# RWKV chunk products on TensorE: 128x128 products of four heads, against 32x32 blocks of all heads side by side

## The chip, the cores and the metric

The kernel runs on one core of one Trainium2 chip. The metric is the device time of one execution in microseconds (us), lower is better; three runs were timed. One more execution was profiled, and all rows below are of that one. TensorE is PE in them, its loading of stationary operands PEld, VectorE DVE, ScalarE ACT, GpSimd POOL, and SPq is the queue from which SyncE starts transfers.

## The reference, cut to what matters

The program is a trunk of two layers: RWKV-7 time mixing, a mixture of experts, windowed attention, a second mixture of experts, each followed by a LayerNorm. The change is in the RWKV layer alone, with 272 tokens (16 learned ones and 256 given ones) and 16 heads of 64 channels. What must be computed there is a recurrence over tokens with one 64x64 state for each head:

```python
def _wkv7_step(S, inp):
    r_t, d_t, k_t, v_t, kk_t, a_t = inp
    sa = jnp.einsum('bhij,bhj->bhi', S, -kk_t)
    S = (S * d_t[:, :, None, :] + sa[..., None] * (kk_t * a_t)[:, :, None, :]
         + v_t[..., None] * k_t[:, :, None, :])
    y = jnp.einsum('bhij,bhj->bhi', S, r_t)
    return S, y
...
    _, y = lax.scan(_wkv7_step, jnp.zeros((B, H, N, N), F32), xs)
```

All of it is in 32-bit floats.

## The kernel before, in words

The recurrence is cut into chunks of 32 tokens (`CHUNK`), nine of them, the last with 16 tokens. Within a chunk the steps depend on each other through a strictly triangular 32x32 matrix for each head; its inverse is built by repeated squaring. Only then are the chunks joined, one after the other, through the state.

The tokens lie in three tiles (`TILES`): 128, 128 and 16 tokens. For a tile, TensorE first turns four channel-major arrays to token-major ones (`tr`, L1521). Then come the products of the 16 heads in four units of four heads, two units at a time ("a pair"). Each product is a 128x128 matmul for one head and all 128 tokens of the tile, and so holds the four 32x32 blocks of the tile's four chunks on its diagonal; the rest of it is multiplied by zero with a mask. In order: `ab`, `ba`, `ak`, `bb`, `bk` (L1558) cross two channel-major arrays; `x2`, `x2t`, `tt2`, `x4`, `x4t`, `tt3`, `x8`, `tt4` square and sum 16-token blocks (L1569); `td`, `f`, `tt5` (L1581, L1569) join two of them to 32; `g1` (L1587), `w12` (L1593, L1595) apply the inverse; `q1` (L1598), `q2` (L1604, L1605) give what each token reads. Last, for the tile, `m` and `kv` (L1624) give each chunk's own step of the state: these already are small products, 32 tokens by 64 channels, each at its own row group and column group of TensorE (`tile_position`).

`state(c)` (L1490, L1499) joins chunk c: `s_c` carries the state, `y_c` reads it, and DVE adds (L2272, L2275, L2278, L2282). A table, `STATE_AFTER`, sets after which product each state stands; states 4 to 7 lie between the products of the 16-token tile, state 8 behind them.

Results go through eight PSUM banks in turn; DVE takes out the crossed products with a mask (L2320) and adds the `tt` ones (L2342), ACT copies the others (L1979). The order on every engine is written out by hand (`rw_order`); `Steps` turns it into semaphore counts. After state 8, `mean` (L1632) begins the group norm, then the output projection, the LayerNorm and the mixture of experts. In that order nothing of the experts starts before the RWKV layer has ended.

Of the kernel before, what the change touches and what calls it, by code (L numbers as in the profile page):

```python
# [24 lines left out]
ALU = mybir.AluOpType  # L25
# [8 lines left out]
T = SEQ + META  # L34
P = 128
# [4 lines left out]
HD = 64  # L40
# [79 lines left out]
def hybrid_trunk(nc, I, out):  # L120
    with ExitStack() as ctx:
# [26 lines left out]
        lowoff = sb("lowoff", [P, P])  # L148
        before = sb("before", [P, P])
# [41 lines left out]
        few_packed = sem("few_packed")  # L191
        score_cleared = sem("score_cleared")
# [3 lines left out]

        def per_tile(steps):
            return [s for t in range(NT) for s in steps(t)]

        UNITS = 4  # L200
# [8 lines left out]
        def one_block(t):  # L209

            return TILES[t][1] <= HALF

        UNIT_STEPS = {
            "pe": ("ab", "ba", "ak", "bb", "bk", "x2", "x2t", "tt2", "x4", "x4t", "tt3", "x8", "tt4", "td", "f",
                   "tt5", "g1", "w12", "q1", "q2"),
            "dve": ("ab", "tt1", "ba", "off", "ak", "bb", "bk", "tt2", "tt3", "tt4", "tt5", "q1"),
            "act": ("x2", "x2t", "x4", "x4t", "x8", "td", "f", "g1", "w12", "q2")}

        def pairs_of(t):

            return 1 if one_block(t) else UNITS // 2

        STATE_AFTER = {"pe": {(1, 0, "x4t"): 0, (1, 0, "g1"): 1, (1, 1, "x4t"): 2, (1, 1, "g1"): 3,
# [9 lines left out]

        def rw_order(t, who):
            o = {"pe": [(f"tr{t}_", 8)], "act": [(f"tr{t}_", 8)], "dve": [(f"bt{t}", 1), (f"kt{t}", 1)]}[who]
            if one_block(t):
                o = [] if who == "dve" else [(f"tr{t}_", 1)]
            for pair in range(pairs_of(t)):
                for n in UNIT_STEPS[who]:
                    if not (one_block(t) and n in ("off", "td", "f", "tt5")):  # L240
                        o += [(f"{n}_{g}_{t}", 1) for g in (2 * pair, 2 * pair + 1)]
                    if (t, pair, n) in STATE_AFTER[who]:
                        o += state_order(STATE_AFTER[who][t, pair, n], who)

            live = len(carried(t))
            if live:
                o += {"pe": [(f"m_{t}", live), (f"kv_{t}", live)], "act": [(f"m_{t}", live)],
                      "dve": [(f"kv_{t}", live)]}[who]
            if t == NT - 1 and who != "act":
                o += state_order(NCH - 1, who)  # L250
            return o
# [3 lines left out]
        def ln_steps(t, halves=True):  # L255
# [7 lines left out]
                   + per_tile(lambda t: rw_order(t, "pe"))  # L263
# [4 lines left out]
                   + per_tile(lambda t: rw_order(t, "act"))  # L268
# [6 lines left out]
                   + per_tile(lambda t: rw_order(t, "dve"))  # L275
# [112 lines left out]
        slot_free[s] = rp.at(f"q2_1_{NT - 1}")  # L388
# [73 lines left out]
        tokV, tokZ = view(7 * 2176, KC, P), view(7 * 2176 + 1024, KC, P)  # L462
        W12 = view(21760, HEADS, 2 * HD)
        UX = 21760 + 2048
        def matrices(slots):
            return [v.rearrange("p (a b) -> p a b", a=4) for v in slots]
# [3 lines left out]
        in_h = [h[:, i // 2, 512 * (i % 2):512 * (i % 2) + 512] for i in range(6)]  # L470
        in_slot = [ring[:, scratch_slot, 512 * i:512 * i + 512] for i in range(3)]
        (X, XT, X2, X2T, OFF, TT, AK, BB, BK) = zip([view(UX + 512 * i, 4, P) for i in range(9)],
                                                    matrices(in_h + in_slot))
        GZ = (view(UX + 9 * 512, 4, HD),
              ring[:, scratch_slot, 3 * 512:3 * 512 + 4 * HD].rearrange("p (a b) -> p a b", a=4))
# [36 lines left out]
        def unit(arr, g, rows):  # L512

            return arr[rows].rearrange("p (a i r) m -> p a r i m", a=2, r=2)[:, g // 2, g % 2]

# [21 lines left out]
        def r_evac(nm, u):  # L537
            base = nm.split("_")[0]
            if base == "ba" and not one_block(int(nm[-1])):
                return rv.at(nm.replace("ba", "off"), u)  # L540
# [51 lines left out]
        def unit_heads(g):  # L592

            return [8 * (g // 2) + 2 * i + g % 2 for i in range(4)]
# [619 lines left out]
        def _(pool):  # L1214
# [58 lines left out]
            load_ln(I["ln_mix_g"][0], I["ln_mix_b"][0])  # L1273
            pool.wait_ge(*rv.at("bias"))
# [17 lines left out]
            pool.wait_ge(*rp.at(f"q2_1_{NT - 1}"))  # L1292
# [68 lines left out]
        def _(pe):  # L1361
# [117 lines left out]
            def state(c):  # L1479
# [15 lines left out]
                pe.wait_ge(*rv.at(f"q1_{2 * pairs_of(t) - 1}_{t}"))  # L1495
# [7 lines left out]
            for t, (r0, n) in enumerate(TILES):  # L1503
                cols = slice(r0, r0 + n)
                tail = one_block(t)
                if tail:
                    n = P
                    pe.wait_ge(few_packed, 5)
                    b = R(f"tr{t}_")
                    nc.tensor.transpose(b[:, 0:P], vP, ident[:, :])  # L1510
                    nc.tensor.transpose(b[:, P:2 * P], zP, ident[:, :]).then_inc(*rp.step(f"tr{t}_"))
                for j, (src, w) in enumerate(() if tail else ((btile, "bt"), (ktile, "kt"), (vT, None), (zT, None))):
                    if w:
                        pe.wait_ge(*rv.at(f"{w}{t}"))
                    for half in range(2):
                        u = 2 * j + half
                        b = R(f"tr{t}_", u)
                        for i in range(4):
                            c = 4 * half + i
                            a_in = src[:, c, 0:n] if w else src[:, c, cols]  # L1520
                            m = nc.tensor.transpose(b[0:n, P * i:P * i + P], a_in, ident[:, :])  # L1521
                        m.then_inc(*rp.step(f"tr{t}_", u))
                for pair in range(pairs_of(t)):
                    both = (2 * pair, 2 * pair + 1)

                    def N(x, g):
                        return f"{x}_{g}_{t}"

                    def four(name, f, ready=(), after=(), in_turns=False):


                        for w in after:
                            pe.wait_ge(*w)
                        for units in (both,) if in_turns else ((g,) for g in both):
                            banks = []
                            for g in units:
                                for steps, nm in ready:
                                    pe.wait_ge(*steps.at(N(nm, g)))
                                banks.append(R(N(name, g)))
                            per = 1 if tail else 4  # L1540
                            for i in range(per):
                                for g, b in zip(units, banks):
                                    m = f(g, i, g if tail else unit_heads(g)[i], b)
                                    if i == per - 1:
                                        m.then_inc(*rp.step(N(name, g)))
                        if (t, pair, name) in STATE_AFTER["pe"]:
                            state(STATE_AFTER["pe"][t, pair, name])

                    def ch(arr, hd):
                        whole, packed = arr  # L1550
                        return packed[hrows(hd), :] if tail else whole[hrows(hd), hd // 2, cols]

                    def token_rows(arr, hd):

                        return arr[:, 0, HD * hd:HD * hd + HD] if tail else arr[0:n, hd // 2, hrows(hd)]

                    def cross(lhs, rhs):
                        return lambda g, i, hd, b: mm_(b[0:n, P * i:P * i + n], ch(lhs, hd), ch(rhs, hd),  # L1558
                                                       start=True, stop=True)

                    of_b, of_k, of_z, of_r = (bT, bP), (kT, kP), (zT, zP), (rT, rP)
                    four("ab", cross(of_b, of_z), after=[rv.at("s0")], in_turns=True)
                    four("ba", cross(of_z, of_b), in_turns=True)
                    four("ak", cross(of_k, of_z), in_turns=True)
                    four("bb", cross(of_b, of_r), in_turns=True)
                    four("bk", cross(of_k, of_r), in_turns=True)

                    def sq(lhs, rhs):
# [331 lines left out]
        def _(act):  # L1900
# [52 lines left out]
            for t, (r0, n) in enumerate(TILES):  # L1953
                cols = slice(r0, r0 + n)
                if t == 0:
                    act.wait_ge(*rv.at("s0"))
# [712 lines left out]
```

## Time and profile before

| what | us |
|---|---|
| timed runs, median (lowest to highest) | 1739.49 (1734.62 to 1746.24) |
| the profiled execution's own time | 1735.73 |
| its span in the trace | 1734.00 |
| RWKV chunk stage, first `tr` to first `mean` | 161.46 to 364.45 = 202.99 |

Rows of a timeline or a chain begin with the start of the stretch in us from the span's start, and then its length in us. A matmul of 32-bit floats leaves two MATMUL records on PE and two LDWEIGHTS records on PEld; one such pair of records is called a pass here. A transpose leaves one. "x128" in a row of the trace thus counts passes, 64 matmuls. "Granted clock" (PEclk) is TensorE's clock as a share of 2.4 GHz: 0.50 is 1.2 GHz. Matmuls overlap, so how fast they follow each other is read from a stretch's length over its count, not from the mean of one.

### The profile page before, as it was taken

How to read it: one execution, taken by the hardware profiler on the slowest of the kernel's cores; microseconds unless marked ns; L12 is line 12 of the kernel's file. 1: busy time of each engine (PE TensorE's matmuls, PEld its weight loads, DVE VectorE, ACT ScalarE, POOL GpSimd, SP SyncE). 2: the span in 40 equal slices, each digit the busy share in tenths (PEclk: the TensorE clock that was granted, in tenths of full speed). 3: DMA queues.
4: the chain of work that ended last, by engine and by line, in shares of the span. 5: the costliest groups of instructions: out<-in, count | busy, mean ns of one | idle time of the engine just before them, and what ended most of it. 6: DMA issues, size and time to landing. Idle time of an engine off the chain costs nothing.

```text
span 1734.0 us, 31109 instructions
## 1 busy us (share of the span) xinstructions
PE 1514.4 (87%) x11472; PEld 1009.8 (58%) x11472; DVE 650.7 (38%) x1629; ACT 340.5 (20%) x782; POOL 327.1 (19%) x400
## 2 busy tenths in 40 slices
PE   6989979888899888888888889979988888888886
PEld 4777979865565555555555347556655555555542
DVE  5353435357233223322332532452333223323326
ACT  1612323221011111111111104311111111111110
POOL 5012000002122222222222130021222222222210
PEclk9999989889899999999999989979999999999998
DMA  6530000035899999999999791187999999999986
GB/s 190 169 107 25 2 2 2 2 100 202 323 397 415 416 415 414 416 416 415 415 415 417 276 301 54 50 351 296 412 414 415 415 415 415 415 415 414 416 335 237
DMA packets 139852, 508.03 MB, mean 293 GB/s; under 512 B 29273, under 2 KB 58273, under 8 KB 104188
## 3 DMA queue, kind: packets, MB, share of 16 engines
q1 hardware_dynamic: 103312, 456.49, 66.0%
q0 software_dynamic: 22288, 41.89, 6.8%
q10 hardware_dynamic: 14172, 8.54, 1.7%
q8 instruction: 56, 0.92, 0.2%
q14 instruction: 24, 0.20, 0.0%
HBM read 501.38 MB, written 36.90 MB: 310 GB/s over the span
## 4 chain that ended last, share of the span: by engine, by line
PE 48%; DMA 39%; DVE 7%; SPq 2%; issue 2%; ACT 1%; ACTq 0%; POOL 0%; POOLq 0%; DVEq 0%
DMA arena<-in_moe_w_up 36%; PE ps L774 11%; PE ps L1395 5%; PE ps L792 5%; PE ps L1569 5%; PE ps L755 2%; DMA arena<-routed 2%; SPq L835 2%; PE ps L762 2%; PE ps L1761 2%; PE ps L1863 2%; PE ps L1719 1%; PE ps L985 1%; PE ps L781 1%; PE ps L1647 1%
## 5 line engine op out<-in xcount | busy, mean ns | idle before, releaser
L774 PE MATMUL ps<-arena 128*64 128x256 f32 x2048 | 234.7, 381 | 62.5 <-DMA arena<-in_moe_w_up 62.5
L774 PE MATMUL ps<-ring,arena 128*64 128x256 f32 x2048 | 239.4, 387 | 55.8 <-DMA ring<-in_moe_w_up 40.8
L767 DVE COPY arena<-ps 128x512 f32<-128x512 f32 x128 | 88.6, 692 | 527.0 <-PE ps L762 527.0
L774 PEld LDWEIGHTS ps<-arena 128*64 128x64 f32 x2048 | 164.8, 137 | 156.2 <-issue 112.7
L774 PEld LDWEIGHTS ps<-ring,arena 128*64 128x64 f32 x2048 | 157.1, 139 | 161.3 <-issue 85.4
L811 POOL DMA_INDIRECT arena<-hrows,arena x128 | 129.9, 1015 | 601.8 <-DVE arena L807 594.0
L816 POOL DMA_INDIRECT routed<-arena x128 | 118.3, 924 | 242.2 <-DVE arena L933 170.5
L933 DVE TENSOR_SCALAR arena<-ps,arena 64x512 f32<-64x512 f32 x128 | 95.1, 743 | 162.2 <-PE ps L792 162.2
L887 ACT COPY arena<-ps 128x256 f32<-128x256 f32 x128 | 47.7, 373 | 551.0 <-PE ps L774 551.0
L897 ACT ACTIVATE arena<-ps,arena 64x512 f32<-64x512 f32 x128 | 87.6, 685 | 206.1 <-PE ps L792 206.1
L792 PE MATMUL ps<-ring,arena 128*64 128x512 f32 x512 | 124.0, 605 | 0.0
L792 PE MATMUL ps<-arena 128*64 128x512 f32 x512 | 123.5, 604 | 0.0
L755 PEld LDWEIGHTS ps<-arena 128*128 128x128 f32 (+1 forms) x768 | 106.5, 192 | 6.8 <-DVE arena L799 2.4
L755 PE MATMUL ps<-arena 128*128 (+2 forms) x768 | 106.7, 243 | 4.2 <-DVE arena L799 2.1
L762 PE MATMUL ps<-ident,arena 128*128 128x128 f32 x512 | 84.9, 289 | 8.7 <-DMA arena<-hrows,arena 8.7
L762 PEld LDWEIGHTS ps<-ident,arena 128*128 128x128 f32 x512 | 54.2, 142 | 57.4 <-issue 48.5
L1395 PE MATMUL ps<-arena,ring 128*128 128x272 f32 x256 | 62.3, 407 | 9.8 <-DVE arena L2178 5.4
L799 DVE SCALAR_TENSOR_TENSOR arena<-arena 128x384 f32<-128x384 f32 x128 | 69.1, 541 | 0.1
L891 ACT ACTIVATE arena<-ps 128x128 f32<-128x128 f32 x128 | 35.5, 278 | 152.4 <-PE ps L781 152.4
L1395 PEld LDWEIGHTS ps<-arena,ring 128*128 128x128 f32 x256 | 50.6, 198 | 21.3 <-DVE arena L2178 5.9
L792 PEld LDWEIGHTS ps<-arena 128*64 128x64 f32 x512 | 31.2, 136 | 48.1 <-issue 48.1
L792 PEld LDWEIGHTS ps<-ring,arena 128*64 128x64 f32 x512 | 31.1, 136 | 47.3 <-issue 47.3
(378 smaller groups left out, 1808.5 us busy)
## 6 DMA issues: line engine op xcount, KB each, us to landing
ring<-in_moe_w_gate SPq DMA_DIRECT2D x64, 1024.0 KB, 22.0
ring<-in_moe_w_up SPq DMA_DIRECT2D x64, 1024.0 KB
ring<-in_moe_w_down SPq DMA_DIRECT2D x64, 1024.0 KB
arena<-in_moe_w_gate SPq DMA_DIRECT2D x64, 1024.0 KB
arena<-in_moe_w_up SPq DMA_DIRECT2D x64, 1024.0 KB
arena<-in_moe_w_down SPq DMA_DIRECT2D x64, 1024.0 KB
arena<-routed SPq DMA_DIRECT2D x16, 1024.0 KB, 15.2
ring<-in_attn_w_qkv SPq DMA_DIRECT2D x6, 1024.0 KB, 11.9
```

Source lines behind the costliest of these rows:

```text
L755: mm = nc.tensor.matmul(dst[:, 0:3], hot[0:n, t, :], vals[0:n, t, :], start=(t == 0), stop=(t == NT - 1))
L762: mm = nc.tensor.transpose(dst[:, P * j:P * j + P], rows[:, P * j:P * j + P], ident[:, :])
L767: return nc.vector.tensor_copy(xgT.rearrange("p (r j) m -> p j r m", r=2), ps[:, bU, :].rearrange("p (j r m) -> p j r m", j=4, r=2))
L774: mm = nc.tensor.matmul(dst[SLOTS * j:SLOTS * j + SLOTS, 0:FF], xgT[:, k, :], slot_of(s + j)[:, FF * k:FF * k + FF], start=(k == 0), stop= ...
L792: mm = nc.tensor.matmul(dst[SLOTS * half:SLOTS * half + SLOTS, :], hid[:, j, :], slot_of(s)[:, D * j + 512 * half:D * j + 512 * half + 512 ...
L799: return nc.vector.scalar_tensor_tensor(out=hot, in0=iota_s[:, order, :].unsqueeze(1).to_broadcast([P, NT, 2 * SLOTS]), scalar=float(first ...
L811: return nc.gpsimd.indirect_dma_start(out=dst, out_offset=None, in_=hrows_d[l], in_offset=bass.IndirectOffsetOnAxis(ap=index, axis=0), bou ...
L816: return nc.gpsimd.indirect_dma_start(out=routed[l], out_offset=bass.IndirectOffsetOnAxis(ap=index, axis=0), in_=src, in_offset=None, boun ...
L897: nc.scalar.activation(ysc[q[1] % 4][:, 512:1024], ps[SLOTS:P, bY[q[1] % 2], :], ACT.Copy, scale=gate_s[q[1] % 8][SLOTS:P]).then_inc(L.y_a, 1)
L933: nc.vector.tensor_scalar(ysc[q[1] % 4][:, 0:512], ps[0:SLOTS, bY[q[1] % 2], :], gate_s[q[1] % 8][0:SLOTS], None, ALU.mult).then_inc(L.y_v, 1)
L1395: m = mm_(b[:, 0:T], slot3(s)[:, k, P * (c % 2):P * (c % 2) + P], xm[MIXBUF[mix]][:, k, :], start=(k == 0), stop=(k == KC - 1))
L1569: return lambda g, i, hd, b: mm_(b[0:n, P * i:P * i + n], lhs[g % 2][0:n, i, 0:n], rhs[g % 2][0:n, i, 0:n], start=True, stop=True)
```

## The change

The four 32x32 blocks on the diagonal of a product are now four matmuls of their own, 32 rows by 32 columns of TensorE, each with its own `tile_position`; the masked rest is not computed. All 16 heads go together, eight to a PSUM bank: even heads are one "side", odd heads the other. `m` and `kv` stay as they were. The 16-token tile (`FEW`) no longer has a pass of its own: its products stand behind those of the same name of tile 0. `g1` moves forward, behind `x2t`. States 1 to 3 stand among tile 1's products, states 4 to 8 behind all products. `td` becomes a matmul with the identity (two passes, where the transpose had one). POOL makes six 32-wide masks, `blocks`, near its beginning.

```diff
+            def cross(t, name, lhs, rhs):
+                banks = [R(f"{name}_{t}", side) for side in range(2)]
+                for pr in range(PAIRS):
+                    for r in range(4):
+                        cols = slice(P * t + CHUNK * r, P * t + CHUNK * r + CHUNK)
+                        for side, b in enumerate(banks):
+                            hr = hrows(side)
+                            m = mm_(b[block_rows(r), CHUNK * pr:CHUNK * pr + CHUNK], lhs[hr, pr, cols], rhs[hr, pr, cols],
+                                    start=True, stop=True, tile_position=(HD * side, CHUNK * r))
...
+            def by_block(t, name, lhs, rhs, *ready):
+                for side in range(2):
+                    for steps, nm in ready:
+                        pe.wait_ge(*steps.at(f"{nm}_{t}", side))
+                    b = R(f"{name}_{t}", side)
+                    for pr in range(PAIRS):
+                        for r in range(4):
+                            m = mm_(b[block_rows(r), CHUNK * pr:CHUNK * pr + CHUNK], lhs[block_rows(r), PAIRS * side + pr, :],
+                                    rhs[block_rows(r), PAIRS * side + pr, :], start=True, stop=True,
+                                    tile_position=(CHUNK * r, CHUNK * r))
+                    m.then_inc(*rp.step(f"{name}_{t}", side))
...
+            pe.wait_ge(few_packed, 5)
+            b = R("tr2_")
+            nc.tensor.transpose(b[:, 0:P], vP, ident[:, :])
+            nc.tensor.transpose(b[:, P:2 * P], zP, ident[:, :]).then_inc(*rp.step("tr2_"))
+            pe.wait_ge(blocks_made, 24)
+            for t in FULL:
+                turn_tokens(t)
...
+                cross(t, "ab", bT, zT)
+                if t == 0:
+                    few_mm("ab", by_head(bP), by_head(zP))
...
+                    b = R(f"g1_{t}", side)
+                    for pr in range(PAIRS):
+                        for r in range(4):
+                            m = mm_(b[block_rows(r), HD * pr:HD * pr + HD], AK[block_rows(r), PAIRS * side + pr, :],
+                                    tokV[block_rows(r), pr, hrows(side)], start=True, stop=True,
+                                    tile_position=(CHUNK * r, CHUNK * r))
...
+                for u in range(4):
...
+                    b = R(f"w12_{t}", u)
+                    for i in range(4):
+                        for r in range(4):
+                            m = mm_(b[block_rows(r), P * i:P * i + P], TT[block_rows(r), 4 * u + i, :],
+                                    ZG[block_rows(r), 4 * u + i, :], start=True, stop=True,
+                                    tile_position=(CHUNK * r, CHUNK * r))
...
+                pe.wait_ge(*ra.at(f"w12_{t}"))
...
+                for name, parts in (("q1", 1), ("q2", 2)):
+                    banks = [R(f"{name}_{t}", r) for r in range(4)]
...
+            for c in range(4, NCH):
+                state(c)
...
+            for i, m in enumerate((up16, low16, lowoff, up32, up32d, ident)):
+                for r in range(4):
+                    nc.gpsimd.tensor_copy(blocks[block_rows(r), i, :], m[block_rows(r), block_rows(r)])\
+                        .then_inc(blocks_made, 1)
+                    pool.wait_ge(blocks_made, 4 * i + r + 1)
             pool.wait_ge(*rv.at("bias"))
```

What stands on TensorE at the start of tile 0, before the change: the transposes, the crossed products of the first eight heads, then the squarings, four heads at a time (the two units lie in `arena` and `h`). A row's "x40" is 40 matmuls.

```order
L1521 MATMUL ps<-ident,arena 128x128 x32
L1558 MATMUL ps<-arena 128x128 x40
L1569 MATMUL ps<-arena 128x128 x4
L1569 MATMUL ps<-h 128x128 x4
L1569 MATMUL ps<-arena 128x128 x4
L1569 MATMUL ps<-h 128x128 x4
```

The same place after the change: all heads' blocks of one product, 64 matmuls, and behind them the two of the 16-token tile (L1537).

```order
L1564 MATMUL ps<-ident,arena 128x128
L1565 MATMUL ps<-ident,arena 128x128
L1559 MATMUL ps<-ident,arena 128x128 x32
L1513 MATMUL ps<-arena 32x32 x64
L1537 MATMUL ps<-arena 128x128 x2
L1513 MATMUL ps<-arena 32x32 x64
L1537 MATMUL ps<-arena 128x128 x2
```

A product of eight heads was eight matmuls, and one of sixteen is now 64: on TensorE the whole program goes from 3703 matmuls to 5687.

The end of tile 0 and the begin of tile 1 on TensorE, before:

```order
L1605 MATMUL ps<-ring,arena 64x128
L1624 MATMUL ps<-arena 64x64 x192
L1521 MATMUL ps<-ident,arena 128x128 x32
L1558 MATMUL ps<-arena 128x128 x40
```

And after, from `td` of tile 0 to the first crossed products of tile 1 (L1671 are `m` and `kv`, L1688 `q1` and `q2`):

```order
L1526 MATMUL ps<-blocks,arena 32x32 x64
L1526 MATMUL ps<-arena 32x32 x128
L1643 MATMUL ps<-ring,arena 32x128 x64
...
L1671 MATMUL ps<-arena 64x64 x192
L1688 MATMUL ps<-arena 64x32 x64
...
L1688 MATMUL ps<-arena 64x32 x128
...
L1559 MATMUL ps<-ident,arena 128x128 x32
L1513 MATMUL ps<-arena 32x32 x320
```

`m` and `kv` are the same 192 matmuls; what stood around them as matmuls of 128 columns is now more such small ones, and `q1` and `q2` come behind them, not ahead.

## Rows read from the trace of the kernel before

**Rows 1.** Busy time and count by engine in stretches, granted clock, DMA.

```profile
core 0: us, PE busy (x) PEld busy (x) DVE busy (x) ACT busy (x) POOL busy (x), PEclk, DMA share, GB/s
161.46:364.45 202.99, 180.97 (x2767) 174.02 (x2767) 91.71 (x171) 63.55 (x124) 0.00 (x0) 0.92 0.02 7
538.00:964.00 426.00, 367.22 (x2676) 227.88 (x2677) 125.97 (x350) 68.67 (x155) 97.57 (x101) 1.00 1.01 411
```

**Rows 2.** The chain that ended last, from 161 us on: start, length, what.

```profile
161.53 3.64 PE ps L1521 x32
...
170.73 14.59 PE ps L1569 x128
...
248.50 5.15 PE ps L1521 x32
...
280.67 1.08 PE ps L1490 x32
281.74 0.91 PE ps L1499 x32
...
343.90 1.90 PE ps L1490 x32
345.80 1.65 PE ps L1499 x32
...
364.45 5.45 PE ps L1632 x16
```

**Rows 3.** PE's timeline at `m` and `kv` of tile 0, then of tile 1.

```profile
235.56 2.13 PE L1624 MATMUL ps<-arena 32*64 32x64 f32 x165
238.91 1.58 PE L1624 MATMUL ps<-arena 32*64 32x64 f32 x128 [1.22 <-issue]
242.64 1.73 PE L1624 MATMUL ps<-arena 32*64 32x64 f32 x91 [2.15 <-issue]
...
330.56 2.92 PE L1624 MATMUL ps<-arena 32*64 32x64 f32 x240
335.92 1.88 PE L1624 MATMUL ps<-arena 32*64 32x64 f32 x128 [2.43 <-issue]
339.37 0.52 PE L1624 MATMUL ps<-arena 32*64 32x64 f32 x16 [1.57 <-issue]
```

**Rows 4.** DMA queue of instructions: packets, MB, share; 161.46:364.45, then 235.5:245.5.

```profile
q8 instruction: 23, 0.38, 0.8%
...
q8 instruction: 3, 0.05, 2.1%
```

**Rows 5.** Stretches as in Rows 1, short ones, for the granted clock.

```profile
241.00:250.00 9.00, 3.22 (x98) 3.04 (x98) 5.74 (x20) 0.34 (x1) 0.00 (x0) 0.51 0.01 2
337.00:347.00 10.00, 8.10 (x149) 6.89 (x138) 6.88 (x19) 0.43 (x2) 0.00 (x0) 0.50 0.01 3
```

**Rows 6.** Who PE waited for in 161.46:364.45: total us, times, longest.

```profile
PE ps L1624 <- issue: 7.4, 4, 2.4
PE ps L1598 <- ACT arena L1998: 4.6, 5, 1.0
```

**Rows 7.** DVE and ACT by form in 161:365: busy us, mean ns, idle before.

```profile
L2320 DVE TENSOR_TENSOR arena<-ps,up 128x512 f32<-128x512 f32 x8 | 5.5, 687 | 26.3 <-PE ps L1558 26.3
...
L1993 ACT COPY arena<-ps 128x256 f32<-128x256 f32 x4 | 1.5, 372 | 8.4 <-PE ps L1587 8.4
```

**Rows 8.** DVE's timeline in state 6: its first and last of four.

```profile
354.17 0.69 DVE L2272 TENSOR_TENSOR arena<-arena,small 128x512 f32<-128x512 f32 x1
...
356.29 0.41 DVE L2282 TENSOR_TENSOR arena<-arena,ps 128x256 f32<-128x256 f32 x1
```

**Rows 9.** POOL's timeline, 0 to 170 us: two of its rows.

```profile
60.42 0.53 POOL L1275 DMA_DIRECT2D biasd<-arena  x1 [32.94 <-DVE arena L2200]
...
148.72 1.24 POOL L1288 COPY arena<-arena 128x128 f32<-128x128 f32 x5
```

More of the change, by code:

```diff
@@ L207, in carried, with blocks_of, both_of @@
             return [c for c in chunk_ids(t) if c < NCH - 1]
[L209 to L223, printed above, removed]
[3 rows of a table removed]
+        FULL, FEW = (0, 1), 2
+        TOGETHER = ("g1", "w12", "q1", "q2")
+        def blocks_of(t, *steps):
+            if t != FEW:
+                return [(f"{n}_{t}", u) for n, u in steps]
+            return [s for n, _ in steps
+                    for s in ([(f"{n}_{FEW}", 1)] if n in TOGETHER else [(f"{n}_{g}_{FEW}", 1) for g in range(2)])]
+        def both_of(t, *steps):
+            return [s for step in steps for s in blocks_of(t, step) + (blocks_of(FEW, step) if t == 0 else [])]
         def state_order(c, who):
@@ L232, in state_order, with states @@
             return ([(f"sp_{c}", 2)] if on and c else []) + ([(f"s_{c}", 1)] if on else []) + [(f"y_{c}", 1)]
+        def states(t, who, *cs):
+            return [s for c in cs if t == 1 for s in state_order(c, who)]
         def rw_order(t, who):
[L235 to L243, printed above, removed]
@@ L538, in r_evac @@
             base = nm.split("_")[0]
-            if base == "ba" and not one_block(int(nm[-1])):
+            if base == "ba" and int(nm[-1]) != FEW:
                 return rv.at(nm.replace("ba", "off"), u)
@@ new lines, in few_mm, with by_head, of_head @@
+            def few_mm(name, lhs, rhs, *ready):
+                for g in range(2):
+                    for steps, nm in ready:
+                        pe.wait_ge(*steps.at(f"{nm}_{g}_{FEW}"))
+                    b = R(f"{name}_{g}_{FEW}")
+                    mm_(b[:, 0:rhs[g].shape[-1]], lhs[g], rhs[g], start=True, stop=True)\
+                        .then_inc(*rp.step(f"{name}_{g}_{FEW}"))
+            def by_head(packed):
+                return [packed[hrows(g), :] for g in range(2)]
+            def of_head(rows):
+                return [rows[:, HD * g:HD * g + HD] for g in range(2)]
@@ new lines, in _, with heads_out @@
+            b = got("tr2_")
+            nc.scalar.copy(fV, b[:, 0:P])
+            nc.scalar.copy(fZ, b[:, P:2 * P]).then_inc(*ra.step("tr2_"))
+            def heads_out(t, name, dst):
+                for side in range(2):
+                    b = got(f"{name}_{t}", side)
+                    nc.scalar.copy(dst[:, PAIRS * side:PAIRS * side + PAIRS, :],
+                                   b[:, 0:CHUNK * PAIRS].rearrange("p (i m) -> p i m", i=PAIRS))\
+                        .then_inc(*ra.step(f"{name}_{t}", side))
@@ new lines, in _ @@
+                        nc.scalar.copy(dst[:, 4 * half:4 * half + 4, :],
+                                       got(f"tr{t}_", u).rearrange("p (i m) -> p i m", i=4)).then_inc(*ra.step(f"tr{t}_", u))
+                for half in range(2):
+                    nc.scalar.copy(ZG[:, :, 0:HD].rearrange("p (a i) m -> p a i m", a=2)[:, :, 4 * half:4 * half + 4, :],
+                                   got(f"tr{t}_", 6 + half).rearrange("p (i a m) -> p a i m", i=4, a=2))\
+                        .then_inc(*ra.step(f"tr{t}_", 6 + half))
@@ new lines, in _ @@
+                heads_out(t, "x2", X2)
+                if t == 0:
+                    few_out("x2", fX2)
+                heads_out(t, "x2t", X2T)
+                if t == 0:
+                    few_out("x2t", fX2T)
+                for side in range(2):
+                    nc.scalar.copy(ZG[:, PAIRS * side:PAIRS * side + PAIRS, HD:P],
+                                   got(f"g1_{t}", side).rearrange("p (i m) -> p i m", i=PAIRS))\
+                        .then_inc(*ra.step(f"g1_{t}", side))
@@ L2007, in _ @@
+                heads_out(t, "f", X2T)
+                for u in range(4):
+                    nc.scalar.copy(W12[:, 4 * u:4 * u + 4, :], got(f"w12_{t}", u).rearrange("p (i m) -> p i m", i=4))\
+                        .then_inc(*ra.step(f"w12_{t}", u))
+                if t == 0:
+                    nc.scalar.copy(in_h[:, 2048:2304], got(f"w12_{FEW}")[:, 0:2 * P]).then_inc(*ra.step(f"w12_{FEW}"))
                 for j in range(len(carried(t))):
@@ L2358, in _ @@
+                if t == 0:
+                    V.tensor_tensor(rT[:, :, 2 * P:T], rT[:, :, 2 * P:T],
+                                    got(f"q1_{FEW}")[:, 0:P].rearrange("p (i m) -> p i m", i=KC), ALU.add)\
+                        .then_inc(*rv.step(f"q1_{FEW}"))
+                    state(0)
+            for c in range(4, NCH):
+                state(c)
             dve.wait_ge(*rv.at(f"y_{NCH - 1}"))
```

477 lines of the change are left out of this document (251 added, 226 removed), and 3 rows, old and new, of the table STATE_AFTER.

## The prediction

> **What bounds the kernel now.** I read the stretches first. The chunk stage takes 202.99 us; TensorE is busy in 180.97 of them, DVE in 91.71, ACT in 63.55, and no data is loaded to speak of [rows 1]. Then the chain of waits: it runs through the stage on TensorE alone, almost, and ends with `mean` at 364.45 [rows 2]. The experts, where the weight stream is the limit (the DMA is busy all the time, [rows 1]), start only after it. So a microsecond of this stage is a microsecond of the kernel, and the stage is TensorE's.
>
> What TensorE does there are passes of 128 columns, at 14.59/128 = 114 ns each [rows 2]. With 2767 passes in the stage that looks like easy prey: a 32x32 block needs a quarter of the columns and four or eight can lie side by side. The rows to look at are therefore those of the small passes that are there already, `m` and `kv`, 384 passes a tile, and they show something else. In a burst they follow each other in 1.58/128 = 12.3 ns. But the bursts break off: 165 passes, 1.22 us of nothing, 128 passes, 2.15 us of nothing, 91 passes; in the next tile 240, a hole of 2.43 us, 128, a hole of 1.57 us, 16 [rows 3]. The holes are put down to "issue": no semaphore, no other engine. They are 7.4 us in total, more than for any other wait of TensorE in the stage [rows 6]. Two bursts have exactly 128 passes, and a pass is two records, so 256 instructions. And there is a DMA queue for instructions: 23 packets, 0.38 MB, in the stage, 16.4 KB each [rows 4]. The stage has 2 x 2767 = 5534 records, 241 for each packet: one packet brings some 256 instructions, 128 passes. In the 10 us of `m` and `kv` three packets came, where the stage has one in 9 us on average. My reading: TensorE eats its instructions faster than they arrive. From one resumption to the next it took 242.64 - 238.91 = 3.73 us and 339.37 - 335.92 = 3.45 us, mean 3.59 us for 128 passes, 28 ns a pass, whatever the passes themselves would take.
>
> **The change part by part.** The order lists give the count: 1984 matmuls more, some 4000 passes, 31 packets. Counted, the stage after has 24 products of 64 matmuls a tile, 6144 passes in the two tiles; 66 transposes; 38 matmuls = 76 passes of the 16-token tile; 480 passes of the states (7 x 64 + 32). That is 6766, or 52.9 packets, against 2767.
>
> *Start.* The transposes still begin at 161.46. The two new ones ahead of them wait for POOL's packing, which the trace has done at 148.72 + 1.24 [rows 9]: nothing, with 11 us of cover. The masks put 24 small copies on POOL behind 27 us, where it then idles 32.94 us before the next step [rows 9]; a copy of 128x128 is 1.24/5 = 0.25 us, so 24 with their waits are some 6 to 12 us: nothing. Transposes at 3.64/32 = 114 ns, 34 of them, and the rest of that packet at 12 to 18 ns: 3.9 + 1.3 = 5.2 us.
>
> *The starved part.* From there to the end of `q2` of tile 1, 52.9 less 1 for the start and 2.25 for states 4 to 8 (288 passes): 49.6 packets x 3.59 = 178.1 us. ACT and DVE are covered by it: a product's results are now two takings of 256 columns, 0.37 us by the row of that size and under the 0.69 of 512 [rows 7], against 3.59 us for a product. The same cover takes the squarings' waits on each other, since one side is multiplied while the other is taken out.
>
> *Packets that take longer than 3.59 us by themselves.* Here TensorE's clock counts. In both `m`/`kv` stretches it fell to 1.2 GHz (0.51 and 0.50 granted, [rows 5]) when TensorE had stood idle between bursts, and the starved part is made of such bursts; I expect the low level for most of it. The 32 transposes of tile 1: 3.64 us, or 5.15 at the low level [rows 2], and 96 passes at 12 to 18 ns, so 1.3 to 3.0 us over; I take 2.0. `w12`, 128 columns a pass: between 12.3 ns (four groups fully side by side, [rows 3]) and 59 ns (the 64-column pass of a state at 1.2 GHz, 1.90/32, [rows 2]), so 0 to 4.0 over for each tile; I take 1.3, nearer to the `m` row, whose groups are laid out alike. `m` must wait for ACT's last taking of `w12`, 1.0 us as `q1` does now [rows 6], hidden or not: 0 to 1.0 each, I take 0.5. States 1 to 3 among tile 1's products: 64 passes at (1.08 + 0.91) to (1.90 + 1.65) us [rows 2] and 64 others: 0 to 1.1 over each, I take 0.5. Sum 2.0 + 2.6 + 1.0 + 1.5 = 7.1, bounds 1.3 to 16.3.
>
> *States 4 to 8.* Four of them used to lie between the 16-token products; now nothing covers them. A state is a chain: TensorE 1.99 to 3.55 us as above, DVE 3 x 0.69 + 0.41 = 2.5 us [rows 8], partly beside it. Four times 2.5 to 3.55, and 1.5 for the last `y`: 11.5 to 15.7, I take 13.6. Before, the 16-token tile and these states took 24.6 us together, from the end of `kv` at 339.89 [rows 3] to `mean` [rows 2].
>
> *Sum.* 5.2 + 178.1 + 7.1 + 13.6 = 204.0 us against 202.99: +1.0. The profiled execution takes 1735.73, its span 1734.00; the median of the timed runs is 1739.49. I put the difference on the median: 1740.5 us, no change that can be measured. A measurement of this kernel can tell about 1%, 17 us, from no change. Bounds of this case: all low 196.1, all high 215.3, and the fetch of 3.45 or 3.73 in place of 3.59 is 7 us either way: -14 to +19, so 1725 to 1759.
>
> **Rivals.** *Faster: the instructions arrive in time.* Then the passes run at their own rate. 6144 at 12.3 to 18 ns (1.73/91 = 19 in the low-clock burst [rows 3]) are 76 to 111 us; the 16-token passes at 114 ns, or twice that, 9 to 18; transposes 7.5 to 9; states 1 to 3 6 to 10.7; the two waits 2; states 4 to 8 11.5 to 15.7: 112 to 166, middle 139. That is 64 us less, 1676. For it: only four holes stand in this trace, and all of them in one line. Against it: they come at once, within 165 passes. The Trainium skill, "Runtime: NRT & Kernel Launch", section "Instruction fetch mechanics", says that TensorE's instruction memory holds 2048 instructions, refilled in blocks of 256 while the current one runs, and that the cost of this is mostly hidden. The block's size agrees with the bursts of 128 passes. Being hidden does not: a tile's `m` and `kv` are 768 records and starve twice, which a full store of 2048 would have carried. By that sentence this rival would be the forecast; by the rows I give it 0.16.
>
> *Slower: row groups that write to one bank take turns.* In `m` and `kv` each row group has a PSUM bank of its own; in `by_block`, `g1` and `w12` all four write into one bank, at different partitions. The only row of that kind is the state (two positions, one bank): 34 ns a 64-column pass at full clock, 59 at 1.2 GHz, and 52 even for 32 columns [rows 2], so hardly side by side. If four groups go like that at the low clock, `g1` takes 128 x 59 = 7.6 us a tile (4.0 over), `w12` twice that, 15.2 (11.6 over, of which 1.3 is counted); eleven 32-column products at half of 59 are 3.8 each (0.2 over). Together 2 x (4.0 + 10.3 + 2.2) = +33 us, 1774. If 32 columns also cost 52 ns, 6.6 us a product, it is +95, 1835; at full clock some +10. It decides from 28 ns a pass on, where the passes become slower than their instructions. For it: the state's rows; against it: two positions cannot show what four do, and 34 ns is also what a load and a stream of 64 columns side by side could give. The Trainium skill, "TensorEngine Tiling (Array Packing)", "Gotcha 1: PSUM Pressure", states that different row tiles cannot use the same PSUM bank at the same time. Which of the two readings it favours is plain; that states run in this very way without trouble keeps me at 0.24.
>
> **How the numbers follow.** Forecast 0.60, faster rival 0.16, slower rival 0.24. Of the forecast 0.04 lies under -1% (a shorter fetch together with full clock), 0.06 over +1%. So faster 0.20, same 0.50 and slower 0.30. The range: the forecast's own is 1725 to 1759; above it must reach into the slower rival, to 1785, which leaves 0.06 there; below I leave the faster rival out, and go to 1720: some 0.80 is inside.
>
> **What would show it.** Right: in the trace after, the instruction queue has some 53 packets in the stage in place of 23, evenly, one in about 3.6 us; TensorE's waits are headed by "issue", well over 50 us in total; bursts of 128 passes; DVE and ACT mostly idle; the granted clock low in the stage; `mean` begins at about 365. If the faster rival holds, "issue" stays small and `mean` begins near 300. If the slower one does, TensorE is busy without holes, and a `by_block` or `w12` pass takes more than 28 ns from start to start. Wrong in another way I would be if the fetch is quicker in a long starved stretch than in the two intervals that I have, 3.45 and 3.73: each 0.1 us of it is 5 us.

## The result, and the profile after

The changed kernel takes 1748.82 us (median of 20 runs, 1738.39 to 1760.75), the kernel before, beside it, 1738.19 (20 runs, 1734.62 to 1746.24): a ratio of 1.0061, 95% interval 1.0043 to 1.0079. That is no change by the bound of 1% that the prediction named, though the interval lies clear of 1: the kernel is some 0.6% slower. The forecast was 1740.5 within 1720 to 1785.

The stretch from the first transpose to `mean`, to be held against [rows 1] (span, then busy time and count of PE, PEld, DVE, ACT and POOL, granted clock, DMA share):

```profile
174.46:386.23 211.77, 145.66 (x6768) 133.50 (x6767) 49.82 (x126) 38.41 (x90) 0.00 (x0) 0.63 0.02 6
```

TensorE's busy time fell by 35.3 us, DVE's by 41.9, ACT's by 25.1, and the stage got 8.8 us longer. TensorE's passes are 6768 in place of 2767. Where the 35 us went is seen in who TensorE waited for in this stretch (total us, times, longest); in [rows 6] the same view had 7.4 us of "issue":

```profile
PE ps L1526 <- issue: 29.7, 19, 2.6
PE ps L1513 <- issue: 15.1, 8, 2.4
PE ps L1688 <- issue: 7.9, 6, 1.4
PE ps L1671 <- issue: 7.0, 4, 2.1
PE ps L1600 <- issue: 1.4, 1, 1.4
PE ps L1513 <- DVE arena L2392: 1.3, 1, 1.3
PE ps L1643 <- issue: 1.3, 2, 1.0
PE ps L1491 <- issue: 0.9, 2, 0.6
PE ps L1671 <- ACT arena L2083: 0.7, 1, 0.7
```

L1526 is `by_block`, L1513 `cross`, L1671 `m` and `kv`, L1688 `q1` and `q2`, L1600 `g1`, L1643 `w12`, L1491 the states. The "issue" rows add up to 63.3 us in 42 holes. With that the books close: holes 63.3 - 7.4 = +55.9, busy time -35.3, other waits 14.6 before (202.99 - 180.97 - 7.4) and 2.8 after, -11.8; together +8.8.

PE's timeline in tile 1, `cross` and then `by_block` (start, length, engine, line, what, how many, idle before it), the rows that answer to [rows 3]:

```profile
281.97 1.40 PE L1513 MATMUL ps<-arena 64*32 64x32 f32 x127 [1.99 <-issue]
285.79 1.59 PE L1513 MATMUL ps<-arena 64*32 64x32 f32 x128 [2.43 <-issue]
289.35 1.59 PE L1513 MATMUL ps<-arena 64*32 64x32 f32 x127 [1.96 <-issue]
...
312.11 1.33 PE L1526 MATMUL ps<-arena 32*32 32x32 f32 x127 [1.95 <-issue]
316.04 1.93 PE L1526 MATMUL ps<-arena 32*32 32x32 f32 x128 [2.59 <-issue]
320.04 1.93 PE L1526 MATMUL ps<-arena 32*32 32x32 f32 x127 [2.07 <-issue]
```

The reader is to see that 128 passes are over in 1.3 to 1.9 us, that the next begin 3.56 to 4.00 us after the burst before them began, and that the profile shows no semaphore and no other engine that TensorE waited for in between. The queue of instructions in the stage, as in [rows 4] (packets, MB, share):

```profile
q8 instruction: 53, 0.87, 1.8%
```

The end of the stage, from the chain of waits (start, length, what), as the last row of [rows 2]:

```profile
372.80 1.36 PE ps L1491 x21
...
386.23 3.93 PE ps L1709 x16
```

One difference of the two profiles is for the most part not the change's. This stage starts at 174.46, the one before at 161.46. Ahead of it, in code that the change leaves alone, TensorE was granted half its clock in this execution: the first of the next rows is the last 14.46 us before the stage after (granted clock 0.51), the second the same stretch before (1.00), by the windows of each kernel.

```profile
160.00:174.46 14.46, 14.46 (x26) 5.94 (x25) 0.00 (x0) 2.32 (x6) 0.00 (x0) 0.51 0.00 0
```

```profile
147.00:161.46 14.46, 13.98 (x48) 6.19 (x46) 1.84 (x7) 3.28 (x9) 2.97 (x7) 1.00 0.00 0
```

In the experiments below, which leave the same code alone, the stage starts between 163.79 and 174.96, so its start moves by 11 us among kernels with the same code ahead of it. None starts as early as 161.46; whether the 2.3 us that are left come from the change isn't shown. So the profiled executions (1755.0 us of span against 1734.0) are further apart than the stage explains; the medians, 10.6 us apart, are near to the stage's 8.8. After the stage both need the same time: 1734.0 - 364.45 = 1369.6 us before, 1755.0 - 386.23 = 1368.8 after.

### The profile page after: what moved, and what is told of

Its sections match the earlier page's. It is cut to its first block, busy times and chain, and to the rows that moved or that the text cites. A ratio compares the mean times of both kernels' runs of the same rounds, so it can differ in the third digit from the quotient of the medians.

```text
span 1755.0 us, 38958 instructions
## 1 busy us (share of the span) xinstructions
PE 1489.7 (85%) x15472; PEld 974.5 (56%) x15472; DVE 609.5 (35%) x1584; ACT 315.1 (18%) x747; POOL 334.1 (19%) x424
## 4 chain that ended last, share of the span: by engine, by line
PE 48%; DMA 38%; DVE 6%; issue 5%; SPq 2%; ACT 1%; ACTq 0%; DVEq 0%; POOL 0%; POOLq 0%
DMA arena<-in_moe_w_up 36%; PE ps L770 11%; PE ps L1396 5%; PE ps L788 5%; PE ps L1526 2%; PE ps L751 2%; SPq L831 2%; PE ps L758 2%; PE ps L1838 2%; PE ps L1940 2%; PE ps L981 1%; PE ps L777 1%; PE ps L1724 1%; DMA arena<-routed 1%; PE ps L1822 1%
## 5 line engine op out<-in xcount | busy, mean ns | idle before, releaser
L770 PEld LDWEIGHTS ps<-ring,arena 128*64 128x64 f32 x2048 | 157.0, 139 | 162.0 <-issue 87.0
L929 DVE TENSOR_SCALAR arena<-ps,arena 64x512 f32<-64x512 f32 x128 | 95.1, 743 | 162.2 <-PE ps L788 159.6
L1526 PE MATMUL ps<-arena 32*32 32x32 f32 x2560 | 38.1, 225 | 27.5 <-issue 27.5
## 6 DMA issues: line engine op xcount, KB each, us to landing
arena<-routed SPq DMA_DIRECT2D x16, 1024.0 KB, 14.6
```

The source lines that it names most:

```text
L770: mm = nc.tensor.matmul(dst[SLOTS * j:SLOTS * j + SLOTS, 0:FF], xgT[:, k, :], slot_of(s + j)[:, FF * k:FF * k + FF], start=(k == 0), stop= ...
L929: nc.vector.tensor_scalar(ysc[q[1] % 4][:, 0:512], ps[0:SLOTS, bY[q[1] % 2], :], gate_s[q[1] % 8][0:SLOTS], None, ALU.mult).then_inc(L.y_v, 1)
L1526: m = mm_(b[block_rows(r), CHUNK * pr:CHUNK * pr + CHUNK], lhs[block_rows(r), PAIRS * side + pr, :], rhs[block_rows(r), PAIRS * side + pr, ...
```

## The experiments

Three theories were put to the test. **Supply:** the stage goes at the pace at which TensorE's instructions arrive, one packet of 256, that is 64 fp32 matmuls or 128 passes, in some 3.6 us. **Passes:** the array's own time for the passes fills the stage. **Hand-over:** the waits for DVE and ACT between the steps do. All seven kernels are edits of the changed kernel, and the ratios are to the kernel before.

### Twice the columns, and twice the instructions

The first kernel moves 64 columns in `by_block` where the change moves 32 (in seven of the eight matmuls that a row group has in a bank), the second issues each matmul of `by_block` twice. Both give the array nearly the same additional columns; only the second needs more instructions.

```diff
 def by_block(t, name, lhs, rhs, *ready):
...
+    n, hd = (1 if pr == PAIRS - 1 else 2), PAIRS * side + pr
-    m = mm_(b[block_rows(r), CHUNK * pr:CHUNK * pr + CHUNK], lhs[block_rows(r), PAIRS * side + pr, :],
-            rhs[block_rows(r), PAIRS * side + pr, :], start=True, stop=True,
+    m = mm_(b[block_rows(r), CHUNK * pr:CHUNK * pr + CHUNK * n], lhs[block_rows(r), hd, :],
+            rhs[block_rows(r), hd:hd + n, :], start=True, stop=True,
```

```diff
-    for r in range(4):
+    for r in (0, 1, 2, 3) * 2:
```

Expected of the first:

> Theory A (supply): the stage is paced by the arrival of TensorE's instructions, one packet of the instruction queue for 64 fp32 matmuls every 3.45 to 4.0 us. Theory B (passes): the passes themselves fill the time. Theory C (hand-over): the waits for DVE and ACT between the steps do. In this kernel the matmuls of the eleven squarings' steps move 64 columns instead of 32 (the block of the next head as well, which the next matmul overwrites), with as many instructions and the same result. A: 128 passes of 64 columns take 3.64 us at 1.2 GHz, as in g1 of the changed kernel, which just fits into a packet's cycle: stage 211.8 us becomes 209 to 222, the time moves by less than 0.6%. B: 2464 passes get 13.3 ns longer (28.4 against 15.1): +33 us, stage 245. C: as A, since no hand-over changes.

Expected of the second:

> Every matmul of the squarings' steps is issued twice, 32 columns each, the second overwriting the first with the same numbers: as many columns for TensorE's array as in the kernel with 64 columns, but 1408 more matmuls. A: 22 packets more at 3.65 to 3.95 us: +80 to +87 us, stage 292 to 299. B: 2816 passes of 10.5 to 15.1 ns more: +30 to +43 us, stage 242 to 255, about what the kernel with 64 columns shows. C: within 5 us of the changed kernel.

Measured: with 64 columns 1745.75 us, ratio 1.0027 (0.9994 to 1.0061); issued twice 1827.29 us, 1.0506 (1.0484 to 1.0528). The stage's window of the one, and of the other:

```profile
174.96:385.67 210.71, 145.68 (x6768) 133.81 (x6767) 49.54 (x126) 38.14 (x90) 0.00 (x0) 0.77 0.02 6
```

```profile
163.79:453.02 289.23, 187.39 (x9583) 172.19 (x9582) 49.80 (x126) 38.02 (x90) 0.00 (x0) 0.59 0.02 5
```

Twice the columns cost nothing (-1.1 us), twice the instructions 77.5 us; the queue brought 75 packets, 22 more, 3.52 us each. That is a little under the 80 to 87 us and 3.65 us that "supply" had set. "Passes" is refuted for `by_block`, since it had 33 and 30 to 43 us for the two, and so is "hand-over" for this part of the stage, which had nothing for the second.

The pair also tells of the clock. The same 16 us of the squarings in tile 0, first in the changed kernel, then with 64 columns:

```profile
228.00:244.00 16.00, 10.50 (x523) 9.44 (x526) 1.42 (x4) 2.77 (x8) 0.00 (x0) 0.50 0.02 4
```

```profile
228.00:244.00 16.00, 9.25 (x517) 8.18 (x506) 1.32 (x4) 2.72 (x8) 0.00 (x0) 1.00 0.02 4
```

The granted clock is 0.50 in the one (1.2 GHz) and 1.00 in the other (2.4 GHz), and 523 and 517 passes are done: the pace doesn't hang on TensorE's clock.

### Fewer instructions for the same result

DVE transposes 32x32 blocks. In the first of these kernels it makes `x2t`, `x4t` and `td` of the full tiles, which only transpose what stands in SBUF.

```diff
-by_block(t, "x2t", X, XT)
-by_block(t, "x4", X2T, X2, (ra, "x2t"))
+by_block(t, "x4", X2T, X2, (rv, "x2t"))
...
+def turned(t, name, dst, src, ready):
+    for side in range(2):
+        dve.wait_ge(*ready[0].at(f"{ready[1]}_{t}", side))
+        V.transpose(out=heads_of_par(dst, side).rearrange("p i m -> p (i m)"),
+                    in_=heads_of_par(src, side).rearrange("p i m -> p (i m)"))\
+            .then_inc(*rv.step(f"{name}_{t}", side))
```

> The products x2t, x4t and td of the full tiles, which only transpose what is there, are made by DVE as 32x32 block transposes out of SBUF instead of by TensorE and an eviction on ACT: 384 matmuls less, 6 packets. A: -21 to -24 us, stage 188 to 191, time about 1727, ratio to the kernel before 0.992 to 0.995. B: 768 passes of 10.5 to 15.1 ns less: -8 to -12 us, ratio about 1.000. C: the chain from x2 over its eviction to x4 gets a DVE instruction longer, nothing else goes: stage within 5 us of 211.8 or longer.

In the second, `ab` with `bb` and `ak` with `bk` are one product each, the blocks of z and of r moving side by side past the same loaded block.

```diff
-cross(t, "ab", bT, zT)
+cross(t, "ab", bT, zrT)
...
-cross(t, "bb", bT, rT)
```

> On top of the DVE transposes, the crosses with the same stationary block go together: ab with bb and ak with bk, 64 moving columns (z beside r) for one loaded block, 256 matmuls less, 640 in all, 10 packets. A: -36 to -40 us, stage 172 to 176, time 1709 to 1713, ratio to the kernel before about 0.984: faster than both. B: -8 to -12 us for the transposes and nothing for the wider crosses, whose columns are as many: ratio about 1.000. C: stage within 5 us of the kernel with DVE transposes alone.

Measured: 1722.69 us, ratio 0.9892 (0.9870 to 0.9914), and 1711.17 us, 0.9835 (0.9814 to 0.9856): both faster than the kernel before by their intervals, and no run of either as slow as the fastest of the changed kernel (1738.39). The windows of the stage, first with DVE's transposes, then with the wider crosses as well:

```profile
166.50:353.52 187.02, 129.59 (x6000) 119.00 (x5999) 54.62 (x138) 33.46 (x78) 0.00 (x0) 0.66 0.02 6
```

```profile
164.04:339.53 175.49, 121.54 (x5488) 111.71 (x5487) 54.20 (x138) 33.46 (x78) 0.00 (x0) 0.68 0.02 6
```

The stage got 24.8 and 36.3 us shorter for 6 and 10 packets: 4.1 and 3.6 us for each. The first lies a little beyond what "supply" had set (stage 188 to 191, ratio 0.992 to 0.995), the second within it; the step from one to the other gave only 2.9 us for each of its four packets, and TensorE's waits for DVE in the stage rose by it from 1.6 to 4.0 us. The wider crosses do as much work in the array with 256 matmuls less; "passes" had nothing for them and the step measured 11.5 us. DVE's transposes took 0.44 us each, 5.1 us for the twelve, beside TensorE's waiting.

### On to fewer still

The third kernel of this row drops `ba`, which is the transpose of `ab`; the fourth puts `x4` into `tt2` and `x8` into `tt3`, so that one loaded block serves the square and the product with TT, and leaves adding, copying and transposing to DVE.

```diff
-cross(t, "ba", zT, bT)
...
-masked_out(t, "ba", "ba", X, low16_b)
+turned(t, "ba", X, XT, (rv, "ab"))
+masked_out(t, "ab", "up", X2T, up32_b)
...
-masked_out(t, "ba", "off", OFF, off_b)
+turned(t, "ot", OFF, X2T, (rv, "up"))
```

```diff
-by_block(t, "tt2", X2, TT, (ra, "x2"), (rv, "tt1"))
-by_block(t, "x4", X2T, X2, (rv, "x2t"))
+two_by_block(t, "tt2", X2, x2t_tt, ("x2t", 1), ("tt1", 1))
...
-by_block(t, "tt3", X, TT, (ra, "x4"), (rv, "tt2"))
-by_block(t, "x8", XT, X, (rv, "x4t"))
+two_by_block(t, "tt3", X, xt_tt, ("x4t", 2))
```

Expected without `ba`:

> On top of the wider crosses, the products ba go (they are the transposes of ab): DVE transposes the masked ab out of SBUF, 128 matmuls less for the two tiles, 2 packets, for 4 DVE instructions more per tile and side pair. A (supply): -7 to -8 us against the kernel with wider crosses, stage 167 to 169, time about 1704, ratio to the kernel before 0.980. C (hand-over): DVE's longer list ahead of x2 (three more instructions of 0.42 to 0.44 us per half) takes back up to 4 us of it, stage up to 172.

Expected with the merged squarings (counted from the changed kernel they leave out 1024 matmuls, which are the 16 packets of the text):

> On top of that, x4 goes into tt2 and x8 into tt3: for one stationary block 64 columns move, the transposed power beside TT; DVE adds, copies the transposed power out and transposes it. 256 matmuls less, 4 packets, 768 less than with wider crosses counted from the changed kernel's 5687 plus 256: 16 packets less than the changed kernel in all. A: -14 to -16 us against the kernel without ba, stage 153 to 155, time about 1689, ratio 0.971. C: each of the four places where a square is handed over has two halves of three DVE instructions (0.42 + 0.42 + 0.44 us and their signals) between TensorE's last matmul and its next: up to 3 us of waiting at each, +12 us at most, stage 155 to 167; then the waits of TensorE end with DVE where they ended with issue, and the rule of packets no longer gives the time.

Measured: 1697.35 us, ratio 0.9755 (0.9705 to 0.9806), and 1686.53 us, 0.9675 (0.9622 to 0.9728), the fastest kernel of the study: 53.1 us less than the kernel before beside it (1739.66). The windows of the stage, first without `ba`, then with the merged squarings:

```profile
165.94:325.53 159.59, 115.76 (x5231) 106.63 (x5231) 56.12 (x146) 33.47 (x78) 0.00 (x0) 0.72 0.02 6
```

```profile
166.94:315.32 148.38, 108.04 (x4719) 99.95 (x4718) 60.19 (x158) 30.43 (x70) 0.00 (x0) 0.77 0.03 6
```

Both expectations missed, in opposite directions. Without `ba` the stage lost 15.9 us where 7 to 8 were expected. A part can be placed: in the kernel with wider crosses the second of them waited 2.69 us for DVE in tile 0, to have the bank of `ab` back, and from the first cross to `x2` it took 15.5 us (167.91 to 183.45); without `ba` it takes 9.0 (169.81 to 178.77): one packet less, and 2.4 us of waits for DVE in place of 3.6. Tile 1 gives 5.0 us (12.0 to 7.0), one packet. PE's timeline of tile 0, wider crosses first, then without `ba`:

```profile
167.91 1.48 PE L1534 MATMUL ps<-arena 64*32 64x64 f32 x128
...
175.79 1.78 PE L1534 MATMUL ps<-arena 64*32 64x64 f32 x106 [2.69 <-DVE arena L2408]
...
183.45 1.49 PE L1547 MATMUL ps<-arena 32*32 32x32 f32 x93
```

```profile
169.81 1.49 PE L1525 MATMUL ps<-arena 64*32 64x64 f32 x128
...
178.77 1.93 PE L1538 MATMUL ps<-arena 32*32 32x32 f32 x128 [1.87 <-DVE arena L2398]
```

The other 4.4 us fit the packets themselves, which came every 3.68 us in this execution and every 3.78 in the one with wider crosses (means of the stretches from one resumption to the next that held one packet), so 0.10 us times 41; why is open. The medians lie 13.8 us apart, so some of the 15.9 may belong to these two executions alone.

With the merged squarings the stage lost 11.2 us where 14 to 16 were expected, and here "hand-over" begins to show. TensorE's waits for DVE, 2.8 us in the kernel without `ba`, are now these:

```profile
PE ps L1542 <- DVE arena L2412: 1.9, 1, 1.9
PE ps L1542 <- DVE arena L2444: 1.7, 2, 1.5
PE ps L1555 <- DVE arena L2444: 1.6, 2, 1.3
PE ps L1542 <- DVE arena L2423: 1.5, 1, 1.5
...
PE ps L1566 <- DVE arena L2412: 0.7, 1, 0.7
PE ps L1693 <- ACT arena L2100: 0.7, 1, 0.7
PE ps L1512 <- DVE arena L2382: 0.3, 1, 0.3
```

7.7 us for DVE, 4.9 more. L2423 is DVE's adding of `tt4` and `tt5` to TT, L2444 its turning of the squares, L2412 its masks. "Issue" still stands at 31.4 us (40.0 without `ba`), so supply remains the larger part, but these four packets gave 2.8 us each where 3.7 was the price.

### Banks of their own for `w12`

The prediction's slower rival had row groups that write to one bank take turns. This kernel keeps `w12`'s 64 matmuls a tile and orders them so that the four row groups are in four banks at any time.

```diff
-for u in range(4):
...
-    for i in range(4):
-        for r in range(4):
-            m = mm_(b[block_rows(r), P * i:P * i + P], TT[block_rows(r), 4 * u + i, :],
+for k in range(4):
+    for i in range(4):
+        for r in (1, 2, 3, 0):
+            u = (r + k) % 4
+            m = mm_(banks[u][block_rows(r), P * i:P * i + P], TT[block_rows(r), 4 * u + i, :],
```

> w12 with the same 64 matmuls per tile in another order: at any time the four row groups write into four different PSUM banks (row group r in bank (r + k) mod 4) instead of all into one. In the changed kernel w12's passes took 36.6 and 49.5 ns at 1.2 GHz, against 28.4 for g1's with half the columns. Theory D (row groups that write to one bank take turns there): w12's passes fall to 28 ns or less, and its stretches of 5.9 and 7.9 us to the pace of the packets, 3.6 to 4.0 us for 128 passes, so the stage gets 3 to 6 us shorter. Rival (the 128 moving columns of fp32 themselves, whichever bank they go to): passes stay at 36 to 50 ns, stage within 1.5 us of 211.8.

Measured, in a single run: 1757.63 us (the kernel before, beside it, 1739.66), stage 215.32. One run gives no verdict on the time; the argument rests on the rows within the trace. `w12` of tile 0 in the changed kernel, then with banks of their own:

```profile
244.98 2.35 PE L1643 MATMUL ps<-ring,arena 32*32 32x128 f32 x39
247.67 3.26 PE L1643 MATMUL ps<-ring,arena 32*32 32x128 f32 x89 [0.34 <-issue]
```

```profile
242.65 5.34 PE L1644 MATMUL ps<-ring,arena 32*32 32x128 f32 x128 [0.58 <-DVE arena L2405]
```

3.26/89 = 36.6 ns a pass in one bank, 5.34/128 = 41.7 ns in four. These two can't be held against each other, since the granted clock was 0.80 in the first stretch and 0.68 in the second; nor were the 36.6 and 49.5 ns of the text above taken at 1.2 GHz throughout (0.80 and 0.59). In tile 1 both kernels have a stretch at 0.50, one bank first, then four:

```profile
347.24:350.00 2.76, 2.76 (x53) 2.76 (x56) 0.00 (x0) 0.95 (x2) 0.00 (x0) 0.50 0.02 6
```

```profile
342.36:346.00 3.64, 3.64 (x68) 3.47 (x72) 0.00 (x0) 0.00 (x0) 0.00 (x0) 0.50 0.02 5
```

2.76/53 = 52 ns in one bank, 3.64/68 = 54 ns in four: separate banks bring the passes nowhere near 28 ns, so the bank isn't what holds them. In the kernel with 64 columns, whose `w12` is that of the changed kernel, all four groups in one bank, the clock stood at 1.00 in tile 1:

```profile
347.68:350.71 3.03, 3.03 (x101) 2.76 (x100) 0.00 (x0) 1.76 (x3) 0.00 (x0) 1.00 0.02 5
```

3.03/101 = 30 ns a pass: what holds `w12` is the clock and its 128 columns. The stage is 3.5 us longer than the changed kernel's, so the rival's "within 1.5 us" missed too. Of that 2.3 us are placed: the four banks are done only at the end, and `m` waited 3.0 us for ACT's takings, where it had waited 0.7.

### All kernels together

The stage against the packets that the queue brought in it: 75 packets 289.2 us; 53 packets 211.8, 210.7 and 215.3; 47: 187.0; 43: 175.5; 41: 159.6; 37: 148.4. The straight line through the eight is 3.74 us a packet and 11.7 us beside, and none lies more than 5.5 us off it. The kernel before, with 23 packets and 203.0 us, isn't on it: there the passes of 128 columns fill the time, not the packets. What follows the stage takes 1368 to 1372 us in all of them: each microsecond of the stage is one of the kernel.

## Why the prediction was right, point by point

**The reading.** That instructions arrive too slowly was read off four holes in one line [rows 3, 6]. It held for the whole stage: 53 packets (52.9 worked out), 6768 passes (6766), bursts of 128, 63 us of "issue" where "well over 50" was named. The two kernels with doubled columns and doubled instructions show the cause; the holes alone would only have argued it.

**Start.** 5.2 us had been put there, 3.9 for the 34 transposes and 1.3 for the passes that fill their packet. The transposes began 13.0 us later than the 161.46 of the text, which is why `mean` began at 386.23 and not near 365. They took 174.46 to 179.65 by themselves, 5.2 us: that it is the same number is luck. The 32 of tile 0 took 4.6 us and not 3.64, at a granted clock of 0.76. The 94 passes behind them take 0.9 us more at 1.22/128 = 9.5 ns, so the term measured 6.1.

```profile
174.94 4.79 PE L1559 MATMUL ps<-ident,arena 128*128 128x128 f32 x32
179.65 1.29 PE L1513 MATMUL ps<-arena 64*32 64x32 f32 x128
```

POOL's masks cost nothing, as said: its timeline has the 24 copies from 27.48 to 35.99, and 24.99 us of idling before its next step, in place of the 32.94 of [rows 9].

```profile
27.48 1.72 POOL L1272 COPY blocks<-up 32x32 f32<-32x32 f32 x4
...
60.98 0.53 POOL L1276 DMA_DIRECT2D biasd<-arena  x1 [24.99 <-DVE arena L2287]
```

**The starved part: the term that was mis-sized.** 49.6 packets at 3.59 us, the mean of the only two intervals at hand. The changed kernel has 31 stretches with one packet between resumptions: 3.44 to 4.22 us, mean 3.79. That is 0.20 us more, times 49.6, +9.9 us. The text had put 5 us on each 0.1 us and named this as the way to be wrong.

**Packets that take longer by themselves.** 7.1 us had been put there. 211.8 - 6.1 - 49.6 x 3.79 - 13.4 = 4.3 us remain: 2.8 us less. This is a remainder and not a measurement: what is measured is the starved part with it, 192.3 us (180.55 to 372.80) where 185.2 were forecast. Its parts were mis-sized. The two `w12` stretches took 5.9 and 7.9 us, 2.3 and 4.3 over 3.59, where 1.3 each had been taken and 4.0 was the bound: the row of 12.3 ns that gave the low end has 64 columns a pass, and `w12` has 128. Over 3.79 they alone make 6.2 us, so other packets came faster than the mean. The transposes of tile 1 took 5.6 us at a granted clock of 0.63; the 5.15 of [rows 2], taken for the low level, stood at 0.71. `m` waited once for ACT, 0.7 us. The low clock came as expected (0.63 in the stage, 0.92 before), but most of it is hidden behind the packets' pace and it sets only the start and these few terms.

**States 4 to 8.** 13.6 us; measured 386.23 - 372.80 = 13.4.

**Sum.** +1.0 us was forecast for the stage; +0.9 for the start, +9.9 for the pace, -2.8 for the longer packets and -0.2 for the states make it +8.8, which is what the stage shows and, within 2 us, what the medians show.

**Faster rival** (instructions arrive in time, 139 us of stage): refuted by every trace. The Trainium skill's sentence in "Runtime: NRT & Kernel Launch", "Instruction fetch mechanics", that the cost of going from one block to the next is mostly hidden, doesn't hold where 128 passes are over in 1.3 to 1.9 us; the size of the block that it gives, 256 instructions, does.

**Slower rival** (row groups writing to one bank take turns): `by_block` follows itself in 10.5 ns at full clock (1.33/127) and 15.1 ns at 1.2 GHz (1.93/128), below the 28 ns from which that rival was to decide, though all four groups write into one bank. `w12` lies above, at 30 ns at a granted clock of 1.00 and 52 at 0.50, but not for its bank, as the run with four banks shows. Its price, +33 us, rested on the state's rows, and those don't carry over to four positions.

**What was not tried.** The 16-token tile beside the first tile was not tried apart from the rest; its share in the 8.8 us is known only from the sum above.

## What to carry to other kernels

Cutting work into small matmuls that the array runs side by side is paid in instructions: count them (an fp32 matmul is four here) before the passes, and set 3.7 us for each 64 matmuls against the array time that is saved. Here 35 us less of busy time on TensorE brought 56 us more of waiting for instructions. The price holds only where the packets are the limit, that is where 64 matmuls are over in less than 3.7 us. Where "issue" holes of about 2 us stand behind bursts of the same length, look for matmuls that share a loaded block, or that only transpose; another engine's 0.44 us transpose took the place of a product of 32 matmuls.

## What the runs showed of the hardware that had not been expected

Four row groups side by side ran about four times as fast as one, at the same clock, also into one bank. A pass of 128 columns by itself takes 114 ns in [rows 2], at a granted clock of 1.00; a quarter of that is 28.5 ns. A `w12` pass of 128 columns took 30 ns at 1.00, and 52 to 54 at 0.50, in one bank or in four. With 64 columns, for which half of 114 and a quarter of that give 14.3 ns (an estimate), a pass took 14.9 ns at 1.00 (1.89/127 in the burst at 240.84 of the kernel with 64 columns) and 28.4 at 0.50 (`g1` of the changed kernel, 3.64/128). Only 32 columns lie clearly above the 7.1 ns that the same estimate gives: they took 10.5 ns at 1.00. The Trainium skill, "TensorE: Matmul & The Clock Gate", section "Wait — 56ns, not 53.3ns?", gives 106.7 ns from start to start for 128 columns in a cold array and 55.6 in a warm one. The 114 ns at a granted clock of 1.00 are about twice the second, so its figures don't give the time of these 32-bit passes; the measurement decides.

The pace of the packets isn't fixed. Stretches with one packet, those with a wait for DVE left out, took 3.32 to 4.34 us in these kernels, means of 3.68 to 3.79 by kernel, at either clock and with 0.02 of the DMA in use. It isn't the moving of the bytes: for nine bursts of the changed kernel, in tile 0 and in tile 1, the queue's packet moved within 0.1 us, 1.1 to 1.3 us after the burst began and 2.3 to 2.9 us before the next one did (burst at 312.11, packet at 313.3, next burst at 316.04). What fills the rest of the 3.7 us, no run separates.
